# A transformer block: the three subtractions that mix the weight blocks of a pair chunk move from VectorE to GpSimd

### What is the reference?

```python
h = h + jnp.concatenate([ret_out, mla_out], axis=-1) @ w_o[l]
m = rmsnorm(h, norm_mlp_g[l])
h = h + jnp.square(jax.nn.relu(m @ w_up[l])) @ w_down[l]   # D_FF = 8192, D_MODEL = 2048
return rmsnorm(h[:, CHUNK:CHUNK + S], final_norm_g)
```

### What does the change do?

The three subtractions are issued by GpSimd, after everything it did before, in the order of the pair chunks. The waits and the operands are the same: the landing of the chunk, the `t_lo` of the pair chunk before, and each the one before it. VectorE's and ScalarE's programs are otherwise unchanged, and nobody's other waits change.

```diff
                 p = PAIR_OF.get(c)
-                if p is not None:
-                    u = raw[raw_of(c)][:].rearrange("p (j f) -> p j f", j=PER_CHUNK)
-                    t_of = t_raw[:].rearrange("p (j f) -> p j f", j=3)
-                if p is not None and part == 0:
-                    dve.wait_ge(raw_landed[raw_of(c)], 16 * landings(c))
-                    if p:
-                        dve.wait_ge(sem["t_lo"], p)
-                    tt(t_of[:, 0:2, :], u[:, 1:3, :], u[:, 2:4, :], ALU.subtract).then_inc(sem["t_31"], 1)
-                    dve.wait_ge(sem["t_31"], p + 1)
-                    tt(u[:, 2, :], u[:, 1, :], t_of[:, 1, :], ALU.subtract).then_inc(sem["t_2"], 1)
-                    dve.wait_ge(sem["t_2"], p + 1)
-                    tt(t_of[:, 2, :], u[:, 0, :], u[:, 2, :], ALU.subtract).then_inc(sem["t_4"], 1)
                 dve.wait_ge(sem["hi_ready"], 2 * c + part + 1 + 2 * more)
...
+            t_of = t_raw[:].rearrange("p (j f) -> p j f", j=3)
+            for p, c in enumerate(PAIR_CHUNKS):
+                u = raw[raw_of(c)][:].rearrange("p (j f) -> p j f", j=PER_CHUNK)
+                pool.wait_ge(raw_landed[raw_of(c)], 16 * landings(c))
+                if p:
+                    pool.wait_ge(sem["t_lo"], p)
+                tt(t_of[:, 0:2, :], u[:, 1:3, :], u[:, 2:4, :], ALU.subtract).then_inc(sem["t_31"], 1)
+                pool.wait_ge(sem["t_31"], p + 1)
+                tt(u[:, 2, :], u[:, 1, :], t_of[:, 1, :], ALU.subtract).then_inc(sem["t_2"], 1)
+                pool.wait_ge(sem["t_2"], p + 1)
+                tt(t_of[:, 2, :], u[:, 0, :], u[:, 2, :], ALU.subtract).then_inc(sem["t_4"], 1)
```

### Where does the old version spend its time?

One profiled execution on the slowest core, in us unless ns is written; L12 is line 12 of the kernel. 1 busy time (PEld: TensorE's weight loads), 2 busy tenths in 40 slices (PEclk: granted clock), 3 DMA queues, 4 the chain that ended last, 5 costly groups with the idle time before them and its releaser, 6 DMA issues.

```text
span 1112.7 us, 15799 instructions
## 1 busy us (share of the span) xinstructions
PE 1095.6 (98%) x6136; PEld 953.7 (86%) x6136; DVE 882.9 (79%) x1222; ACT 673.1 (60%) x1012; POOL 66.6 (6%) x78
## 2 busy tenths in 40 slices
PE   7999999999999999999999999999999999999997
PEld 7899999999878888888888888888888888888885
DVE  6986868777787666679877979887879896888965
ACT  8665666666656656566665556665556656556644
POOL 0001111111114330000000000000000000000000
PEclk9999999999999999999999999999999999999999
DMA  9644444443356545555664555665555655555751
GB/s 364 217 152 151 154 150 152 152 142 140 137 189 201 183 147 189 190 189 189 196 231 178 189 190 188 204 214 189 189 189 177 230 198 191 188 189 190 254 200 76
DMA packets 29592, 206.89 MB, mean 186 GB/s; under 512 B 3408, under 2 KB 3664, under 8 KB 5200
## 3 DMA queue, kind: packets, MB, share of 16 engines
q1 hardware_dynamic: 29232, 205.59, 53.3%
q10 hardware_dynamic: 288, 0.31, 0.1%
HBM read 203.79 MB, written 2.10 MB: 185 GB/s over the span
## 4 chain that ended last, share of the span: by engine, by line
PE 96%; ACT 1%; DVE 1%; DMA 1%; issue 0%; SPq 0%; POOL 0%; DVEq 0%; POOLq 0%
PE acc L392 66%; PE ps_kn L392 7%; PE ps_v L392 6%; PE ps_x L392 5%; PE ps_qn L392 4%; PE ps_qr L392 4%; PE ps_y L392 4%; DMA x_in<-x_all 1%; ACT xs L862 0%; DVE lo L1187 0%; ACT hi L818 0%; PE ps_qn L685 0%; PE ps_kn L557 0%; PE ps_y L585 0%; PE ps_qr L685 0%
## 5 line engine op out<-in xcount | busy, mean ns | idle before, releaser
L392 PE MATMUL acc<-xs,hi 128*128 128x512 f32 (+1 forms) x1952 | 586.9, 363 | 0.0
L1187 DVE TENSOR_TENSOR lo<-raw,hi 128x1024 fp32r<-128x1024 f32 (+1 forms) x379 | 459.4, 1219 | 119.9 <-ACT hi L818 115.8
L818 ACT ACTIVATE hi<-raw 128x1024 fp32r<-128x1024 f32 (+1 forms) x379 | 397.8, 1051 | 191.6 <-PE acc L392 94.6
L392 PE MATMUL acc<-xs,lo 128*128 128x256 f32 (+1 forms) x1648 | 454.9, 284 | 6.9 <-DVE xs L1220 6.8
L392 PEld LDWEIGHTS acc<-xs,hi 128*128 128x128 f32 x1952 | 346.0, 190 | 51.9
L392 PEld LDWEIGHTS acc<-xs,lo 128*128 128x128 f32 x1648 | 311.9, 189 | 14.1 <-issue 6.7
L818 ACT ACTIVATE half_b<-acc 128x256 f32<-128x256 f32 x100 | 38.3, 383 | 139.4 <-PE acc L392 139.3
L392 PE MATMUL acc<-hid,hi 128*128 128x512 f32 x256 | 91.8, 399 | 0.0
L392 PE MATMUL ps_kn<-hi,act_p 128*128 128x512 f32 x192 | 74.9, 390 | 0.0
L392 PE MATMUL acc<-hid,lo 128*128 128x256 f32 x256 | 69.5, 281 | 1.1 <-DVE hid L1187 1.1
L392 PEld LDWEIGHTS acc<-hid,hi 128*128 128x128 f32 x256 | 48.1, 188 | 9.8
(11 more groups left out here) (317 smaller groups left out, 1405.4 us busy)
## 6 DMA issues: line engine op xcount, KB each, us to landing
raw<-w_up SPq DMA_DIRECT2D x64, 1024.0 KB, 4.8
raw<-w_down SPq DMA_DIRECT2D x64, 1024.0 KB, 4.9
raw<-w_in SPq DMA_DIRECT2D x42, 1024.0 KB, 4.9
raw<-w_o SPq DMA_DIRECT2D x16, 1024.0 KB, 5.0
h_res<-x_frames SPq DMA_DIRECT2D x1, 2048.0 KB, 8.4
x_in<-x_all SPq DMA_DIRECT2D x3, 544.0 KB, 7.6
consts<-consts_in SPq DMA_DIRECT2D x1, 1218.5 KB, 9.9
raw<-w_in SPq DMA_DIRECT2D x2, 512.0 KB, 9.2
```

Of the source, the lines that this page charges most:

```text
L392: return pe.matmul(o, l, m, start=start, stop=stop)
L818: return act.activation(o, i, ACT.Copy)
L1187: return dve.tensor_tensor(o, a, b, op)
```

### What were the times without the change?

| | |
|---|---|
| time, median of 3 | 1114.76 us (1114.6 to 1114.81) |
| profiled execution: its time, its span | 1114.61 us, 1112.7 us |
| busy share TensorE, VectorE, ScalarE, GpSimd | 98%, 79%, 60%, 6% |
| chain that ended last | TensorE 96% |
| the three subtractions on VectorE, in the pair chunk of 881.72 us | 1.22, 0.69, 0.69 us |
| load of a `w_down` chunk, issue to landing | 4.9 us (one is issued at 871.83 us) |
| granted TensorE clock | 0.998 |

### What was expected?

TensorE was taken to bound the down projection; the `t_raw` loop at 11.4 us against 10.27, less a 3.7 us reserve, costs 4.4 us in each of three segments, 13 us: 1128 us, range 1114 to 1165.

### Did it help?

Change in run time: +2.0%.

The changed kernel takes 1136.33 us (median of 4 runs, 1136.22 to 1136.64) against 1114.68 us: a ratio of 1.0196, 95% interval 1.0184 to 1.0209. It is 21.6 us slower. The forecast was 1128 us, 13 us slower.

The account below looks back on a forecast made before the run.

Parts of the forecast that it names:

- The three subtractions leave an engine that bounds nothing: Down projection: TensorE busy 90.00 of 90.00 us, VectorE 74.32, so taking subtractions off VectorE gains nothing by itself.
- The loop: Down projection, through `t_raw`: three subtractions, `t_hi`, `t_lo` take 11.4 us against TensorE's 10.27, 1.15 us over per pair chunk.
- a slowing of 1.3: GpSimd's three subtractions in the down projection: assumed middle rate, 7.7 us in place of 5.9 undisturbed.
- a slow group of lines: GpSimd's 128x256 tensor_tensor elsewhere, with VectorE at work beside it: 1.20 us against 0.74 undisturbed.
- The reserve: Down projection: `t_lo` is done 3.67 us before TensorE's products need it; taken off each segment's 8.0 us, leaving 4.4.
- 7.1 us for the three subtractions: Rival: GpSimd stays near 0.74 us per 256 columns and the reserve swallows all, 1114.8 us; chance 0.35 within 0.2%.
- its slow case: GpSimd at the slow rate: loop 13.3 us, about 17 us lost in each of three segments, 5 in the last, 57 us.

Follow-up runs that it names:

- the idle load: Kernel before the change, plus four GpSimd subtractions of 128x512 per pair chunk on a place nobody reads: 1163.63 us, ratio 1.0439.

### Why was the prediction right in its direction and short in its size?

The main cause: GpSimd's subtractions and VectorE's instructions with two operands in SBUF hold each other up, and both sides pay. The three subtractions had taken 2.6 us of VectorE for each pair chunk. With them on GpSimd, three of VectorE's four `lo` in a pair chunk's turn are lengthened from 1.22 us to 3.43, 2.31 and 2.13 us, 4.2 us more. GpSimd's own three take 7.57 us, where undisturbed they would take 2.41 + 1.29 + 1.29 = 4.99 us. With the same number of columns subtracted on GpSimd for nobody, beside the old kernel, the time was 1163.63 us against 1114.7. With memsets in their place it was 1115.07 us. With VectorE's `lo` of the chunks between the pair chunks cut to an eighth of its columns, and all else as changed, it was 1114.79 us.

This reaches TensorE, which needs a turn in 10.27 us, in two ways. The wait loop through the one `t_raw` (three subtractions, `t_hi`, `t_lo`) takes 11.18 us, and in the turns where the time is lost the chain that ended last goes round it. Without the 2.58 us that GpSimd is slowed it would take 8.6 us, an estimate from these rows. The other way needs no such loop: VectorE was busy 10.60 us of each turn. An estimate of a turn in which the two engines only alternate is 4 x 1.14 us for the `lo`, 1.67 for the `t_lo` (the steps from one VectorE start to the next in the profile before), and 2.27 + 1.15 + 1.15 for GpSimd (its ends after VectorE's in the profile after), 10.8 us, which is over 10.27 too.

The Trainium skill, "SBUF — State Buffer", section "Who interferes with whom", states that a Vector instruction with two SBUF inputs contends with a GpSimd instruction that reads SBUF, and not with one that only writes it. The traces agree on both halves: 1442 against 1219 ns for the mean `lo` in the changed kernel, 1219 ns beside memsets. The same page of the Trainium skill, section "Summary: rules for kernel authors", states that the second one to issue is blocked until the first finishes. The traces agree: a `lo` started during a GpSimd subtraction ends 1.08 us after it in the changed kernel (533.66 against 532.58 us) and 1.07 us after it beside the idle load (536.00 against 534.93 us).

- **Direction.** The forecast was slower with a chance of 0.63, at 1128 us in a range of 1114 to 1165. It came out at 1136.33 us, 21.6 us slower in place of 13.
- **"The three subtractions leave an engine that bounds nothing", and can only arrive late.** This step failed. It priced VectorE as if it kept its durations. VectorE became 95% busy in these turns (10.60 of 11.18 us), more than TensorE's 10.27, and the chain of waits, nearly all TensorE before, has it for 11%.
- **The loop.** Forecast at 11.4 us a turn against 10.27, measured 11.18. The loop is what sets the pace of the changed kernel's turns, as forecast. That its length came out so near is luck: it stood on 5.9 us for an undisturbed GpSimd and a slowing of 1.3 picked between two rates, 7.7 us; measured are 4.99 us and a slowing of 1.52, 3.26 + 2.15 + 2.16 = 7.57 us.
- **The loop is not the only limit.** With the first subtraction freed from `t_lo` by a second place for its result, the kernel took 1133.98 us, 2.35 us back out of 21.6. Behind the first interval of each segment the cut halved the loss, from 19.4 to 9.1 us, and in the first intervals it cost some 8 us, as GpSimd's earlier start met a `t_lo` (1.75 to 3.72 us). VectorE stayed 96% busy, and a second loop, over the chunk buffers and their loads, took 10.9 us a turn with VectorE's lengthened instructions in it.
- **What the prediction did not look for.** It read from a slow group of lines that VectorE's work beside GpSimd makes GpSimd slow. It did not ask for the other half, VectorE's instruction in the same place. In the profile before, a small VectorE instruction beside those slow GpSimd sums took 0.88 us, where one of the same width elsewhere took 0.42: the sign was there.
- **The reserve.** Counted as 3.67 us a segment, the lead that `t_lo` had in the middle of a down projection. This is the term that was mis-sized. In the changed kernel TensorE waits for `t_lo` at the second pair chunk already (0.5 us). GpSimd works beside the end of the up projection, where VectorE's `r`, `lo` and `act_p` go from 0.43, 1.22 and 0.42 us to 2.17, 2.32 and 1.52 us. The loss was 6.4 us in each of three segments in place of 4.4, and 2.6 in the last in place of none, together 21.8 us in place of 13. Seven intervals at 0.91 us over and no reserve give the same 6.4 us, but not interval by interval: the first is only 0.5 us over, and the stop at the fifth pair chunk adds 0.4.
- **The largest gap is not a cause.** TensorE's interval of 14.31 us at the fifth pair chunk came from ScalarE's read-outs queued behind its wait for GpSimd. With them put ahead of it, the kernel took 1134.64 us, and the rest of that loss moved to the intervals after.

Two sums of the prediction are a little off and change nothing: at 7.1 us for the three subtractions the reserve would miss the loop by 0.4 us a segment, and its slow case, 57 us, lies above its own range.

Open: how the 21.6 us divide between the loop and VectorE's own pace. Cutting the loop also starts some of GpSimd's work earlier and makes `t_hi` and `t_lo` in two pieces in some pair chunks, and the run that relieves VectorE shortens both the loop and the turns. A GpSimd instruction that reads a single operand was not tried.

### What carries over to other kernels?

Work taken from VectorE to GpSimd is not taken away if both read two operands from SBUF: price it as GpSimd's time undisturbed and, beside it, as an addition to every VectorE instruction that it meets, and compare that sum with what was relieved. In a wait loop, count the VectorE instructions that GpSimd has to let through, even where nothing waits for them. Look in the profile before for a place where the two already run side by side, and read both engines' durations there. When an interval in the trace is large, move what it waits for before calling it the cause: a pace set elsewhere pays its debt wherever an engine happens to stop. And when a loop is cut and little comes back, look interval by interval: a gain in one place can hide behind a new loss in another.

### What did the hardware show that was not expected?

- A GpSimd subtraction of 128x1024 takes 2.41 us undisturbed and one of 128x512 1.29 us (in the kernel with VectorE's `lo` cut), 1.9 to 2 times VectorE's 1.22 and 0.69 us. Beside VectorE's `lo` they take 3.26 and 2.15 us.
- What a VectorE instruction loses is what is left of GpSimd's subtraction when it starts. It then ends 1.08 us after GpSimd's if it has 1024 columns and 0.28 us after with 256, in the changed kernel and beside the idle load alike, and 0.55 us after with 512, beside the idle load.
- VectorE instructions with one of their two operands in PSUM are not lengthened. In the timeline of the changed kernel, the last row here, which reads `ps_y` in PSUM, lies within a GpSimd subtraction and keeps its 0.68 us:

```profile
506.42 2.17 DVE L1660 SCALAR_TENSOR_TENSOR r<-z,rstd 128x256 f32<-128x256 f32 x1
...
556.39 2.17 POOL L1728 TENSOR_TENSOR t_raw<-raw 128x512 f32<-128x512 f32 x1
...
557.31 0.68 DVE L1187 TENSOR_TENSOR res<-ps_y,res 128x512 f32<-128x512 f32 x1
```

- A VectorE instruction of 256 columns was lengthened fivefold, from 0.43 to 2.17 us (the first row above). A small instruction can lose as much as a large one, since what is added is set by GpSimd's instruction and not by its own size.
